# Seven buffers of the token mixer cleared by GpSimd, not by VectorE

**Profiler page.** One profiled execution on the slowest core, in us unless ns is written; L12 is line 12 of the kernel. 1 busy time (PEld: TensorE's weight loads), 2 busy tenths in 40 slices (PEclk: granted clock), 3 DMA queues, 4 the chain that ended last, 5 costly groups with the idle time before them and its releaser, 6 DMA issues.

```text
span 2477.8 us, 48143 instructions
## 1 busy us (share of the span) xinstructions
PE 2379.9 (96%) x18201; PEld 2144.8 (87%) x18201; DVE 1462.7 (59%) x2429; ACT 1197.9 (48%) x2054; POOL 138.1 (6%) x238
## 2 busy tenths in 40 slices
PE   7999999999999999999999899999999998998998
PEld 5786777777787878999999788999999997898998
DVE  5436546555335556876665764676566657666664
ACT  4536534333325464664444546454454445555553
POOL 1214300000000030000000000000000000000000
PEclk9999999999999999999999999999999998999999
DMA  8640135555333302556555433555546553344654
GB/s 306 216 170 10 42 104 170 162 162 157 110 96 107 103 18 88 182 168 191 162 175 171 136 101 98 155 162 177 172 140 189 171 178 100 105 154 145 191 180 130
DMA packets 101199, 356.44 MB, mean 144 GB/s; under 512 B 11344, under 2 KB 13040, under 8 KB 101072
## 3 DMA queue, kind: packets, MB, share of 16 engines
q1 hardware_dynamic: 86704, 304.45, 39.3%
q0 software_dynamic: 14368, 50.24, 6.4%
HBM read 352.55 MB, written 1.05 MB: 143 GB/s over the span
## 4 chain that ended last, share of the span: by engine, by line
PE 82%; DVE 8%; ACT 4%; issue 3%; DMA 1%; DVEq 1%; ACTq 0%; SPq 0%; POOL 0%
PE ps L732 21%; PE ps L734 21%; PE ps L733 21%; DVE wl L1734 3%; PE ps L749 2%; PE ps L750 2%; PE ps L877 2%; PE ps L753 2%; PE ps L892 2%; PE ps L794 2%; PE ps L863 2%; ACT wh L1276 2%; DMA ada_raw<-in_w_ada 1%; DVE conv L2341 1%; PE ps L800 1%
## 5 line engine op out<-in xcount | busy, mean ns | idle before, releaser
L1734 DVE TENSOR_TENSOR wl<-raw,wh 128x1024 fp32r<-128x1024 f32 x574 | 701.3, 1223 | 506.4 <-ACT wh L1276 503.1
L732 PE MATMUL ps<-hH,wh 128*128 128x272 f32 (+2 forms) x2864 | 890.8, 311 | 8.8 <-DVE silu L2391 3.1
L733 PE MATMUL ps<-hL,wh 128*128 128x272 f32 (+2 forms) x2864 | 872.4, 305 | 0.0
L734 PE MATMUL ps<-hH,wl 128*128 128x272 f32 (+2 forms) x2864 | 871.5, 304 | 0.0
L1276 ACT ACTIVATE wh<-raw 128x1024 fp32r<-128x1024 f32 x574 | 602.4, 1052 | 346.3 <-PE ps L734 321.3
L732 PEld LDWEIGHTS ps<-hH,wh 128*128 128x128 f32 x2864 | 542.3, 189 | 47.2 <-issue 15.6
L734 PEld LDWEIGHTS ps<-hH,wl 128*128 128x128 f32 x2864 | 542.6, 189 | 20.0
L733 PEld LDWEIGHTS ps<-hL,wh 128*128 128x128 f32 x2864 | 543.0, 190 | 18.5 <-issue 0.5
L732 PE MATMUL ps<-actH,wh 128*128 128x272 f32 (+2 forms) x1136 | 344.7, 303 | 3.0 <-DVE wl L1734 2.0
L733 PE MATMUL ps<-actL,wh 128*128 128x272 f32 (+2 forms) x1136 | 344.4, 303 | 0.0
L734 PE MATMUL ps<-actH,wl 128*128 128x272 f32 (+2 forms) x1136 | 344.0, 303 | 0.0
(11 more groups left out here) (300 smaller groups left out, 2890.8 us busy)
## 6 DMA issues: line engine op xcount, KB each, us to landing
raw<-in_w_ffn_gu SPq DMA_DIRECT2D x176, 512.0 KB, 3.5
raw<-in_w_mix SPq DMA_DIRECT2D x98, 512.0 KB, 3.5
raw<-in_w_up SPq DMA_DIRECT2D x88, 512.0 KB, 3.6
raw<-in_w_ffn_down SPq DMA_DIRECT2D x64, 512.0 KB, 3.6
ada_next<-in_w_ada POOLq DMA_DIRECT2D x48, 512.0 KB, 3.9
ada_rest<-in_w_ada POOLq DMA_DIRECT2D x32, 512.0 KB, 4.6
raw<-in_w_out SPq DMA_DIRECT2D x32, 512.0 KB, 3.5
raw<-in_w_down SPq DMA_DIRECT2D x32, 512.0 KB, 3.6
```

Source lines behind the costliest of these rows:

```text
L732: pe.matmul(out, a_h, b_h, start=start, stop=False)
L733: pe.matmul(out, a_h, b_l, start=False, stop=False)
L734: return pe.matmul(out, a_l, b_h, start=False, stop=stop)
L1734: dve.tensor_tensor(wl[:, slot, :], raw[:, slot, :], wh[:, slot, :].bitcast(F32), ALU.subtract).then_inc(l_split, 1)
```

**Old kernel.**

| what | value |
|---|---|
| time, median of 3 runs | 2477.65 us (2476.6 to 2478.34) |
| the profiled execution: own time, span | 2479.54 us, 2477.8 us |
| TensorE busy | 2379.9 us (96%) |
| VectorE busy | 1462.7 us (59%) |
| ScalarE busy | 1197.9 us (48%) |
| GpSimd busy | 138.1 us (6%) |
| TensorE's share of the chain that ended last | 82% |
| VectorE's share of that chain | 8% |
| GpSimd's TENSOR_SCALAR of 128x512, line 708, mean of one | 627 ns |
| VectorE's sums of squares ahead of the mixer's first norm, layer 0, end | 1392.11 us |
| TensorE's matmuls on those sums (L851), layer 0, start | 1393.02 us |
| VectorE idle after it has cleared `xlev`, layer 0 | 3.44 us |

**Task.**

```python
def token_mixer(h, key_valid, w_in, w_alpha_up, b_alpha, b_f, g_gla_out, w_fox_o, w_gla_o, w_out):
    fq, fk, fv, ff, gq, gk, gv, ga, gr, g_merge_a, g_merge_b = jnp.split(h @ w_in, points, axis=-1)
    log_f = jax.nn.log_sigmoid(ff.astype(jnp.float32) + b_f.astype(jnp.float32)) * valid
    o_fox = fox_attention(to_heads(fq, FOX_HEADS), ..., log_f.transpose(0, 2, 1), key_valid)
    log_a = jax.nn.log_sigmoid((ga @ w_alpha_up) + b_alpha) * (valid / GLA_GATE_TEMP)
    o_gla = gla_chunked(to_heads(gq * (GLA_DK ** -0.5), GLA_HEADS), to_heads(gk, GLA_HEADS), ...)
    ...
    return y @ w_out

for l in range(DEPTH):
    h = h + 0.5 * rmsnorm(swiglu(rmsnorm(h, g_pre_ffn1[l]), ...), g_post_ffn1[l])
    mix = token_mixer(rmsnorm(h, g_pre_mix[l]), ...)
    h = h + rmsnorm(mix, g_post_mix[l])
    h = h + 0.5 * rmsnorm(swiglu(rmsnorm(h, g_pre_ffn2[l]), ...), g_post_ffn2[l])
```

**Change tried.** The seven memsets leave VectorE's loop and are issued by GpSimd, after the last tile of the residual of the first feed-forward network has been added to `xT` (`x_tile`). A new semaphore `pool_set` counts them. VectorE waits for it at the head of `forgets` (step 6), ScalarE before it fills `nsel` (step 8); TensorE waits for ScalarE's `mix_set` alone.

```diff
                     pool.dma_start(dst, src).then_inc(mix_tables, 16)
+                pool.wait_ge(x_tile, 8 * post_before[norms["post_ffn1", l].idx] + 8)
+                pool.memset(xlev[:, 0], 1.0).then_inc(pool_set, 1)
+                pool.memset(xlev[:, 1], 1.0).then_inc(pool_set, 1)
+                pool.memset(cum_hl[:].bitcast(F32), 0.0).then_inc(pool_set, 1)
+                pool.memset(nsel[:].bitcast(F32), 0.0).then_inc(pool_set, 1)
+                pool.memset(att[:], 0.0).then_inc(pool_set, 1)
+                pool.memset(att0[0:NMETA], 0.0).then_inc(pool_set, 1)
+                pool.memset(mask[:, 0:T2 - P], 0.0).then_inc(pool_set, 1)
...
-                        pe.wait_ge(mix_set, 2 * (l + 1))
+                        pe.wait_ge(mix_set, l + 1)
...
-                        act.wait_ge(mix_set, 2 * l + 1)
+                        act.wait_ge(pool_set, 7 * (l + 1))
...
                 def forgets():
 
+                    dve.wait_ge(pool_set, 7 * (l + 1))
                     dve.wait_ge(z_in, l + 1)
...
-                    if ci == 4:
-                        dve.memset(xlev[:, 0], 1.0)
-                        link(dve.memset(xlev[:, 1], 1.0))
-                    if ci == 5:
-                        dve.memset(cum_hl[:].bitcast(F32), 0.0)
-                        dve.memset(att[:], 0.0)
-                    if ci == 7:
-                        dve.memset(att0[0:NMETA], 0.0)
-                        dve.memset(mask[:, 0:T2 - P], 0.0)
-                        dve.memset(nsel[:].bitcast(F32), 0.0).then_inc(mix_set, 1)
```

More of the change, by code:

```diff
@@ L420, in build_program @@
         mix_evicted = sem("mix_evicted")
+        pool_set = sem("pool_set")
         mix_set = sem("mix_set")
```

**After the run.** Change in run time: -0.24%.

| | before | after |
|---|---|---|
| median of 15 runs each | 2477.65 us (2474.06 to 2481.84) | 2472.92 us (2462.64 to 2476.99) |
| ratio, 95% interval | | 0.9976 (0.9968 to 0.9984), about 4 to 8 us less |
| profiled execution: own time, span | 2479.54, 2477.8 us | 2470.41, 2468.6 us |
| VectorE busy | 1462.7 us | 1455.2 us |
| GpSimd busy | 138.1 us | 144.8 us |

The profiled execution of the changed kernel is 2.5 us faster than its median, and that of the kernel before 1.9 us slower than its own. The spans of the two traces differ by 9.2 us, then, and the medians by 4.7 us. Starts are best compared by their distance from the mixer's first eviction (an eviction is VectorE's scaled copy of a chunk's sums out of PSUM; the first one writes `small`), since the first eviction of layer 0 itself is 2.1 us earlier in the changed kernel's trace, ahead of anything that the memsets can have moved.

What follows compares the result with a forecast made beforehand. The prediction took TensorE to bound the kernel as a whole, but not where the change acts. 2477.65 - 6.6 (shorter chain) - 6 (clock) = 2465 us, 8 times in 10 between 2459 and 2473.

Steps and rivals of the forecast that it cites:

- a shorter chain: Waits through VectorE and ScalarE, about 1406 to 1425 us: 1.35 + 1.97 = 3.3 us less per layer, 6.6 in two.
- Where the change acts: About 1406 to 1425 us, again in layer 1: waits run through VectorE and ScalarE while TensorE stands idle.
- The two on `xlev`: Memsets on VectorE followed by 3.44 us of idle VectorE; removing them was to give nothing.
- VectorE's own part: Beside ScalarE's fills of nsel: VectorE's branch shortens by about 1.4 us more, so it isn't the later one.
- the clock term: Around the edge matmuls: TensorE's idle stretches shrink, its clock holds in most cases; 3 us per layer, 6 in two.
- The strongest way to the other side: Before the mixer, GpSimd's writes slow VectorE's sums of squares: 3.5 us lost per layer, 2484 us; slower 0.03.

**Why the prediction was right and wrong.**

The prediction said 2465 us, 12.7 us less: 6.6 us from a shorter chain and 6 us from TensorE's clock. The measured gain is 4.7 us between the medians (4 to 8 us by the interval), and 8.1 us in a second measurement (ratio 0.9970). The 2472.92 us lie in the predicted range of 2459 to 2473 us, but at its very edge, and that does not support the sum, since its second half, the clock's, does not show in the times. **The main cause of the gain is the shorter chain of waits through VectorE and ScalarE ahead of the matmuls on `edge`: these edge matmuls start 26.05 us behind the mixer's first eviction (VectorE's first scaled copy of a chunk's sums out of PSUM) where it was 29.47 us, in each of the two layers, 6.9 us in all.** What came of it by the end can be read from the traces: from the first eviction of layer 0 to the end of the span it is 1082.7 and 1080.2 us in two traces of the kernel before, and 1075.6 and 1073.7 us in two of the changed one, on the mean 6.8 us less.

Each execution's time multiplied by its mean granted clock estimates what it would take at full clock. The mean of that product is 2435.2 us in 31 executions of the kernel before and 2433.1 us in 12 others, 2434.6 us over all 43; it is 2428.9 and 2427.7 us in 15 and 12 of the changed one (standard errors 0.7 to 1.4 us). That is 5.7 and 6.9 us less, about as much as the shorter chain gives. This measure is rough, as it counts low clock as lost time also where TensorE stands idle for a part of it. From 10 to 50 us, long before the first memset, both traces of the changed kernel have a clock of 0.79 and 0.83 and both of the kernel before 1.00, while TensorE is busy for only about 35 of the first 50 us. And for the two partial changes the product fell by less than their chains did: 1.0 us with the clearing of `nsel` alone moved (two chains make 3.7) and 1.9 us with that of `cum_hl` and `att` alone (2.6), each with a standard error of 1.3 to 1.6 us.

Where the change acts was right. Before, TensorE waited for VectorE and ScalarE there, and the memsets on `cum_hl`, `att` and `nsel` were pieces of that chain. With the clearing of `cum_hl` and `att` alone moved to GpSimd, the edge matmuls start 1.29 us sooner (1.35 predicted); with that of `nsel` alone, 1.87 us sooner (1.97 predicted). The times agree for `nsel` (5.4 us less, where two chains make 3.7) and show nothing for the other two (1.1 us less, ratio 0.9998, 0.9986 to 1.0010). The two on `xlev` gave next to nothing, as predicted: the eviction of step 5, behind them, is 0.08 us sooner. The rest, about 0.25 us, was not measured alone; the clearing of `att0` and of the part of `mask` were pieces of 0.06 and 0.16 us of the old chain.

One sentence of this step was wrong, with no effect on its size: that VectorE's own part would not be the later one. Before, VectorE waited 0.71 us for ScalarE's exponentials, the longer branch:

```profile
1423.01 0.19 DVE L2004 TENSOR_TENSOR edge<-edge,qk 128x32 f32<-128x32 f32 x1 [0.71 <-ACT dec L1508]
```

After, both branches end almost together (ScalarE's last exponential at 1417.41 us, VectorE ready at 1417.5 us), and the chain of waits goes over VectorE alone. By these times another microsecond off ScalarE's fills would give nothing now.

The step that failed is the clock term, half of the sum: "I count 3 us in each layer, 6 us in two", from the expectation that TensorE's shrunken waits ahead of the edge matmuls would let the clock hold. The waits shrank as forecast (2.07 and 1.74 us to 0.83 and 0.94 us), but the clock fell all the same, in both layers of both traces of the changed kernel. The time at the lower level (1.2 of 2.4 GHz) behind the edge matmuls, by the windows, is 10.0, 13.8, 10.0 and 10.2 us in the four mixers traced of the kernel before, and 7.0, 6.6, 10.0 and 6.6 us in four of the changed one. From the first eviction to that of step 15 (the sixteenth chunk), which lies behind the low stretch, the means of two traces are 67.4 and 65.2 us before and 63.2 and 60.1 us after: 9.3 us less in the two layers together, 6.9 of it the chain and 2.4 us the clock, not 6. With two traces of each kernel the clock's part is uncertain: in layer 0 of the changed kernel the distance was 62.5 us in one and 64.0 us in the other.

Even these 2.4 us do not show by the end: from the first eviction on the traces differ by the chain's 6.8 us alone. The mean granted clock of whole executions is no higher either, 0.9820 and 0.9816 before and 0.9825 and 0.9822 after; time x (1 - clock) gives a loss of 44.6 and 45.7 us in an execution before, and 43.2 and 44.1 us after. The traces show low clock in other places as well. Here are two stretches in the kernel before, and then in the changed one (PE, PEld, DVE, ACT, POOL busy; granted clock; DMA share; GB/s); the first holds the end of layer 0's last feed-forward network and its norms:

```profile
1820.00:1860.00 40.00, 36.21 (x263) 34.79 (x263) 26.59 (x50) 22.16 (x41) 0.00 (x0) 0.96 0.38 121
2225.00:2260.00 35.00, 32.32 (x272) 31.94 (x271) 21.16 (x38) 17.52 (x28) 0.00 (x0) 1.00 0.46 138
```

```profile
1820.00:1860.00 40.00, 36.20 (x253) 34.78 (x252) 27.63 (x54) 22.30 (x40) 0.00 (x0) 0.91 0.39 119
2225.00:2260.00 35.00, 32.16 (x257) 31.77 (x256) 20.55 (x32) 19.91 (x34) 0.00 (x0) 0.95 0.51 164
```

TensorE is busy for as long there, yet the changed kernel has the lower clock, in its second trace too: 40 x 0.05 + 35 x 0.05 = 3.8 us. Whether the earlier end of the mixers brings that about or chance does, eight traces can't settle, and the cause stays open. In the first stretch the kernel with `cum_hl` and `att` alone moved has 0.91, and the one with `nsel` alone and both kernels with the waits filled have 0.96. In the second only the two traces of the kernel before have 1.00; the six others have 0.95, also that of the kernel before with its waits filled.

That the waits bear on the clock is supported by their filling, but not proved. With extra matmuls in both waits, and apart from them only the order of TensorE's waits on semaphores changed, the changed kernel took 2467.2 us (ratio 0.9949 against the kernel before, where it has 0.9970 without them), and the kernel before took 2474.2 us (0.9969, where it has 0.9996 without them). The edge matmuls did not move, and in the kernel before the clock behind them was 0.93 and 0.89, where it had been 0.80 and 0.77. The mean clock of whole executions was 0.9845 and 0.9852 in these two, but it was 0.9846 also in the kernel with `nsel` alone moved, whose two waits were not filled (0.99 and 0.94 us). What failed is that waits of about half the length would be harmless. What else takes the clock down stays open: in the filled changed kernel it held at 1.00 in layer 1 and fell in layer 0 (0.86), with the same instructions and the same remaining idle time (0.15 and 0.27 us). The edge matmuls, which use 64 rows and partly 16 columns of the array, come right behind; whether they have a part in it was not tested.

The Trainium skill, in TensorE: Matmul & The Clock Gate, section "What's actually happening", says that the window in which the clock gate looks at TensorE's activity is free-running and doesn't start anew with a kernel. The traces are compatible with that, though they don't show it: in two traces of the changed kernel equal instructions at equal distances got stretches of low clock of 6.8 and about 10 us. The same page, under "HAM oscillation", warns of long idle gaps between matmuls; here the clock fell behind two short ones, of 0.83 and 0.94 us with 0.5 us of work between them, so short gaps were not enough here to keep the clock up.

The strongest way to the other side was that GpSimd's writes would hold up VectorE's sums of squares just ahead of the mixer. That didn't happen; the rows are in the last section. GpSimd needed 3.3 us for the seven memsets, where 4.4 us had been estimated from 627 ns for a TENSOR_SCALAR of 128x512. That 627 ns is a mean over 128x512 and 128x256 instructions; those of 128x512 alone took 695 ns, which would have made 4.8 us. The memsets were cheaper than either.

**What to carry to other kernels.**

Constants that a stage needs belong to an engine that is idle well ahead of it, and what that gives can be read from the chain of waits: only the pieces that lie on it count (here about 1.3 us for `cum_hl` and `att` and 1.9 us for `nsel` in each layer), and those followed by idle time (two of 0.5 us on `xlev`) do not. Count a clock term only if the change takes the idle time ahead of the fall away altogether, and then as a range from nothing to full; halving two waits left the program's mean clock at 0.982. When the spans of two traces differ by more than the medians do, compare the distances between the same two instructions in several traces, and each execution's time multiplied by its mean clock, before explaining the difference; the product is rough where low clock falls on stretches in which TensorE is often idle.

**What the runs showed of the hardware.**

GpSimd clears nearly as fast as VectorE: 952 ns against 912 ns for 128x1024 float32, 552 ns against 512 ns for 128x544. For 128x1024 that is 0.93 ns for each element of a partition, less than the 1.36 ns of its TENSOR_SCALAR of 128x512 (695 ns in the kernel before).

GpSimd's memsets didn't slow VectorE beside them here. VectorE's timeline of the changed kernel while GpSimd still writes, to 1388.3 us:

```profile
1385.93 1.22 DVE L1743 TENSOR_TENSOR wl<-raw,wh 128x1024 fp32r<-128x1024 f32 x1
1387.07 0.43 DVE L1764 TENSOR_TENSOR nrstd<-nsq 128x272 f32<-128x272 f32 x1
1387.54 2.34 DVE L1764 TENSOR_TENSOR nrstd<-nrstd,nsq 128x272 f32<-128x272 f32 x5
```

The same three took 1.22, 0.43 and 2.35 us in the kernel before, with GpSimd idle. The Trainium skill, in SBUF — State Buffer, section "Who interferes with whom", says that a VectorE instruction with two SBUF inputs contends with a GpSimd instruction that reads SBUF, and not with one that only writes it. All three have two SBUF inputs and the memsets only write, and the rows agree.

The same instructions at the same distances don't fix how long the clock stays low. Two traces of the changed kernel have 0.86 and 0.80 in the same stretch of layer 0, which is 3 us more at the lower level and 1.4 us more until step 15.
